# Working off the experts of a mixture-of-experts layer in an order found on the chip

## The edit

Each expert gets a place from 0 to 31. Experts 0, 1 and 2 keep places 0, 1 and 2. The other 29 are ranked by a key, 64 times the item count less the expert's number; with q the rank from the lightest (0) to the heaviest (28), the place is 31 - (8q mod 29). So the lightest is last, and going on by one place moves 11 ranks on, modulo 29. The ranking is done on VectorE with two small matmuls that spread a diagonal over all rows. The first item of each place and the slot offsets come from comparisons of places instead of from a fixed triangle, and one more table (place_i, the expert at each place) tells SyncE which expert's weights to load. The table's readers wait for both tables.

```diff
@@ SyncE: load_later_expert, moe_loads @@
                 ended = sp.value_load(n0_i[0:1, bass.ds(e - (NBUF - 1), 1)], min_val=1, max_val=MAX_ITEMS)
+                expert = sp.value_load(place_i[0:1, bass.ds(e, 1)], min_val=NBUF, max_val=NE - 1)
                 sp.wait_ge(m["up"], ended)
-                w1e = m_w1[l][bass.ds(e, 1), :, :].rearrange("a (p k) n -> p (a k) n", k=KD)
+                w1e = m_w1[l][bass.ds(expert, 1), :, :].rearrange("a (p k) n -> p (a k) n", k=KD)
...
-                sp.wait_ge(m["tables"], 1)
+                sp.wait_ge(m["tables"], 2)
@@ VectorE: moe_dve @@
                 then(v.tensor_scalar(cn[0:NE, 1:2], cn[0:NE, 1:2], 1.0, None, ALU.add))
+                dve.wait_ge(own_made, 1)
+                then(v.scalar_tensor_tensor(key[0:NE, :], cn[0:NE, 1:2], key_scale[0:NE, :], key_base[0:NE, :],
+                                            ALU.mult, ALU.add))
+                v.tensor_scalar(diag, ident[0:NE, 0:NE], key[0:NE, :], None, ALU.mult).then_inc(lists_in, 1)
                 v.tensor_copy(cntb[0:NE, :], cn[0:NE, 1:2].to_broadcast([NE, P])).then_inc(lists_in, 1)
+                dve.wait_ge(lists_out, 4 * l + 2)
+                then(v.tensor_scalar(above, ps[6][0:NE, 128:128 + NE], key[0:NE, :], None, ALU.is_gt))
+                then(v.tensor_reduce(order[0:NE, :], above, AX, ALU.add))
+                then(v.tensor_scalar(stride[0:NE, :], order[0:NE, :], -8.0, 224.0, ALU.mult, ALU.add))
+                then(v.tensor_scalar(wrapped[:, 0:7], wraps[0:NE, :], stride[0:NE, :], None, ALU.is_le))
+                then(v.tensor_reduce(place[0:NE, :], wrapped[:, 0:7], AX, ALU.add))
+                then(v.scalar_tensor_tensor(order[0:NE, :], order[0:NE, :], 8.0, place_base[0:NE, :], ALU.mult, ALU.add))
+                then(v.scalar_tensor_tensor(place[0:NE, :], place[0:NE, :], 29.0, order[0:NE, :], ALU.mult, ALU.add))
+                v.tensor_scalar(diag, ident[0:NE, 0:NE], place[0:NE, :], None, ALU.mult).then_inc(lists_in, 1)
+                then(v.tensor_scalar(starts, iota_p[0:NE, :], place[0:NE, :], None, ALU.is_gt))
+                then(v.tensor_scalar(there, iota_p[0:NE, 0:NE], place[0:NE, :], None, ALU.is_equal))
+                dve.wait_ge(lists_out, 4 * l + 3)
+                v.tensor_scalar(behind, ps[6][0:NE, 192:192 + NE], place[0:NE, :], float(CAP), ALU.is_gt, ALU.mult)\
+                    .then_inc(lists_in, 1)
...
-                dve.wait_ge(lists_out, 2 * l + 2)
+                dve.wait_ge(lists_out, 4 * l + 4)
+                v.tensor_copy(place_i[0:1, :], ps[6][0:1, 48:48 + NE]).then_inc(m["tables"], 1)
@@ TensorE: moe_pe @@
-                pe.wait_ge(lists_in, 2 * l + 2)
-                mm(ps[6][0:1, 8:8 + NE + 1], cn[0:NE, 1:2], tri[0:NE, 0:NE + 1], start=True, stop=True)
-                mm(ranks, cntb[0:NE, :], tri_cap[:, :].unsqueeze(1).to_broadcast([NE, NT, NE]),
+                for i, at in enumerate((128, 192)):
+                    pe.wait_ge(lists_in, 5 * l + 2 + 2 * i)
+                    mm(ps[6][0:NE, at:at + NE], ones[0:NE, 0:NE], diag, start=True, stop=True).then_inc(lists_out, 1)
+                pe.wait_ge(lists_in, 5 * l + 5)
+                mm(ps[6][0:1, 8:8 + NE + 1], cn[0:NE, 1:2], starts, start=True, stop=True)
+                mm(ps[6][0:1, 48:48 + NE], expert_no[0:NE, :], there, start=True, stop=True)
+                mm(ranks, cntb[0:NE, :], behind.unsqueeze(1).to_broadcast([NE, NT, NE]),
                    start=False, stop=True).then_inc(lists_out, 1)
```

More of the change, by code:

```diff
@@ L165, in trunk @@
         cmp_n = route(EXTRA + 1)
+        diag, above, wrapped, behind = (cand.rearrange("p t n -> p (t n)")[0:NE, i * NE:(i + 1) * NE] for i in range(4))
+        starts = el.rearrange("p t n -> p (t n)")[0:NE, 0:NE + 1]
+        there = el.rearrange("p t n -> p (t n)")[0:NE, 2 * NE:3 * NE]
         at[0] = POS0 + 2 * T
@@ L174, in trunk @@
         gw = col[:, 40:44]
+        key, order, stride, place = (col[:, 44 + i:45 + i] for i in range(4))
         w12 = sb("w12", [P, 8])
@@ L206, in trunk @@
         tri = sb("tri", [P, P])
-        tri_cap = sb("tri_cap", [NE, NE])
         tri_in = sb("tri_in", [P, P])
@@ L214, in trunk @@
         thr = sb("thr", [P, EXTRA + 1])
+        place_i = sb("place_i", [1, NE], I32)
+        iota_p = sb("iota_p", [P, NE + 1])
+        wraps = sb("wraps", [P, 7])
+        own = sb("own", [P, 4])
+        expert_no, key_scale, key_base, place_base = (own[:, i:i + 1] for i in range(4))
         ps_four = [ctx.enter_context(nc.psum_tensor(f"ps{i}", [P, 4 * COL], F32)) for i in range(2)]
@@ L275, in trunk @@
         end_moved = sem("end_moved")
+        own_made = sem("own_made")
         lists_in = sem("lists_in")
@@ L395, in load_later_expert @@
                 ended = sp.value_load(n0_i[0:1, bass.ds(e - (NBUF - 1), 1)], min_val=1, max_val=MAX_ITEMS)
+                expert = sp.value_load(place_i[0:1, bass.ds(e, 1)], min_val=NBUF, max_val=NE - 1)
                 sp.wait_ge(m["up"], ended)
-                w1e = m_w1[l][bass.ds(e, 1), :, :].rearrange("a (p k) n -> p (a k) n", k=KD)
-                w3e = m_w3[l][bass.ds(e, 1), :, :].rearrange("a (p k) n -> p (a k) n", k=KD)
-                w2e = m_w2[l][bass.ds(e, 1), :, :].rearrange("a (p c) n -> p (a c) n", c=KE)
+                w1e = m_w1[l][bass.ds(expert, 1), :, :].rearrange("a (p k) n -> p (a k) n", k=KD)
+                w3e = m_w3[l][bass.ds(expert, 1), :, :].rearrange("a (p k) n -> p (a k) n", k=KD)
+                w2e = m_w2[l][bass.ds(expert, 1), :, :].rearrange("a (p c) n -> p (a c) n", c=KE)
                 sp.dma_start(w1_sb[s], w1e).then_inc(m["w13"][s], 16)
@@ L466, in _ @@
             make(g.memset(tri[:, :], 1.0))
-            make(g.memset(tri_cap[:, :], float(CAP)))
             make(g.memset(tri_in[:, :], 1.0))
@@ L478, in _ @@
                         allow_small_or_imprecise_dtypes=True))
+            make(g.iota(iota_p[:, :], pattern=[[1, NE + 1]], base=0, channel_multiplier=0,
+                        allow_small_or_imprecise_dtypes=True))
+            make(g.iota(wraps[:, :], pattern=[[29, 7]], base=29, channel_multiplier=0,
+                        allow_small_or_imprecise_dtypes=True))
+            make(g.iota(expert_no, pattern=[[0, 1]], base=0, channel_multiplier=1,
+                        allow_small_or_imprecise_dtypes=True))
             make(g.iota(pos_i[:, 0:1], pattern=[[0, 1]], base=0, channel_multiplier=1))
@@ L489, in _ @@
                             pattern=[[1, P]], channel_multiplier=-1).then_inc(const_ready, 1)
-            g.affine_select(out=tri_cap[:, :], in_=tri_cap[:, :], compare_op=ALU.is_ge, fill=0.0, base=-1,
-                            pattern=[[1, NE]], channel_multiplier=-1).then_inc(const_ready, 1)
             g.affine_select(out=tri_in[:, :], in_=tri_in[:, :], compare_op=ALU.is_ge, fill=0.0, base=0,
@@ L514, in item_tables @@
                 m = moe[l]
-                pool.wait_ge(lists_in, 2 * l + 1)
+                pool.wait_ge(lists_in, 5 * l + 1)
                 for i in range(2):
@@ L639, in moe_act @@
                 a.activation(dexp, dexp, ACT.Exp).then_inc(route_exp, 1)
-                act.wait_ge(m["tables"], 1)
+                act.wait_ge(m["tables"], 2)
                 total = act.value_load(n0_i[0:1, NE:NE + 1], min_val=1, max_val=MAX_ITEMS)
@@ L654, in _ @@
             act.dma_start(gain[:, :], a_norm[0].partition_broadcast(P)).then_inc(norm["a"]["gain"], 16)
-            act.wait_ge(const_ready, 6)
+            act.wait_ge(const_ready, 5)
             a.activation(junk[:, 0:1], eps[:, :], ACT.Sqrt).then_inc(act_step, 1)
@@ L882, in moe_dve @@
                 v.tensor_tensor(dexp, m2, m1, ALU.subtract).then_inc(route_exp_in, 1)
-                dve.wait_ge(lists_out, 2 * l + 1)
+                dve.wait_ge(lists_out, 4 * l + 1)
                 then(v.tensor_copy(cn[0:NE, 0:1], ps[6][0:NE, 0:1]))
@@ L1014, in router_blocks @@
                 logits_of(NT - 1)
-            dve.wait_ge(const_ready, 6)
+            dve.wait_ge(const_ready, 5)
             then(v.tensor_scalar(pos_i[:, 0:1], pos_i[:, 0:1], CAP - 1, None, ALU.bitwise_and))
@@ L1051, in _ @@
                             split_lo(1 - j, 2 * r + j + 1)
+            then(v.tensor_scalar(key_scale, expert_no, float(NBUF), 64.0, ALU.is_ge, ALU.mult))
+            then(v.tensor_scalar(place_base, expert_no, float(NBUF), None, ALU.is_lt))
+            then(v.scalar_tensor_tensor(key_base, place_base, -1e6, expert_no, ALU.mult, ALU.subtract))
+            then(v.tensor_scalar(stride, expert_no, -7.0, -39.0, ALU.mult, ALU.add))
+            then(v.tensor_tensor(place_base, place_base, stride, ALU.mult))
+            v.tensor_scalar(place_base, place_base, 1.0, -193.0, ALU.mult, ALU.add).then_inc(own_made, 1)
             dve.wait_ge(wst_done, 3)
@@ L1377, in moe_pe @@
                 keep_busy(7, 24)
-                pe.wait_ge(lists_in, 2 * l + 1)
+                pe.wait_ge(lists_in, 5 * l + 1)
```

(4 more changed lines are left out.)

## The program it belongs to

```python
def hierarchical_moe(h, w_group, b_group, w_expert, b_expert, w1, w3, w2):
    ...
    g_sel = jnp.argmax(g_logits, axis=-1).astype(jnp.int32)      # one group of 8 experts
    ...
    top_p, top_i = lax.top_k(e_prob, TOP_K)                      # two experts in it
    top_p = top_p / jnp.sum(top_p, axis=-1, keepdims=True)
    weights = g_w * top_p
    ...
        hid = jax.nn.silu(xb @ w1[e]) * (xb @ w3[e])
        return hid @ w2[e]
    ...
    out = jnp.zeros((T + 1, D), ys.dtype).at[tok_buf].add(ys)[:T]
```

## Baseline

| what | before |
|---|---|
| median of 3 runs | 1609.67 us |
| the profiled execution's own time | 1607.09 us |
| its span | 1605.2 us |
| mean granted TensorE clock, share of full speed | 0.972 |
| PE busy | 1481.4 us (92%) |
| HBM read | 458.15 MB |
| idle of PE before line 1429, ended by a DMA of expert weights | 76.0 us |
| share of the chain that ended last: PE / DMA of expert weights | 78% / 17% |

### Its profile

How to read it: one execution, slowest core, us unless ns; L and a number is a source line. 1 busy time by engine, 2 the same in 40 slices (tenths; PEclk the granted TensorE clock), 3 DMA queues, 4 the chain that set the end, 5 groups by cost and what they waited for, 6 DMA issues and landing times.

```text
span 1605.2 us, 45462 instructions
## 1 busy us (share of the span) xinstructions
PE 1481.4 (92%) x18877; PEld 1003.0 (62%) x18878; DVE 978.0 (61%) x2082; ACT 472.1 (29%) x796; POOL 25.7 (2%) x63
## 2 busy tenths in 40 slices
PE   8999999999999899987999999989999999967667
PEld 6888888855555455544778864568655555534334
DVE  5347642477777677764733567844777778754445
ACT  6442221422222122211642554524122222211111
POOL 3000000000000000000000000000000000000000
PEclk9999999999999999998999999999999999998889
DMA  6321323989999999999323122245899997999995
GB/s 222 113 105 53 105 105 111 388 358 429 430 426 430 427 429 403 429 428 422 98 81 106 66 92 80 76 176 238 346 427 430 428 403 289 407 429 429 428 428 220
DMA packets 55481, 461.11 MB, mean 287 GB/s; under 512 B 4496, under 2 KB 4640, under 8 KB 30848
## 3 DMA queue, kind: packets, MB, share of 16 engines
q1 hardware_dynamic: 51728, 453.00, 68.4%
q10 hardware_dynamic: 2192, 4.23, 0.8%
q0 software_dynamic: 1504, 3.07, 0.7%
HBM read 458.15 MB, written 2.13 MB: 287 GB/s over the span
## 4 chain that ended last, share of the span: by engine, by line
PE 78%; DMA 17%; DVE 3%; issue 2%; ACT 0%; SPq 0%; DVEq 0%; ACTq 0%
PE ps L1429 18%; DMA EB<-in_m_w 17%; PE ps L1273 10%; PE ps L1275 9%; PE ps L1274 9%; PE ps L1418 8%; PE ps L1439 8%; PE ps L1401 5%; PE ps L1644 2%; PE ps L1679 1%; PE ps L1698 1%; PE ps L1713 1%; PE ps L1531 1%; PE ps L1269 1%; PE ps L1335 1%
## 5 line engine op out<-in xcount | busy, mean ns | idle before, releaser
L1429 PE MATMUL ps<-EB,SCR 128*32 128x256 f32 x6016 | 371.9, 403 | 89.6 <-DMA EB<-in_m_w 76.0
L1429 PEld LDWEIGHTS ps<-EB,SCR 128*32 128x32 f32 x6016 | 197.6, 116 | 256.2 <-issue 130.2
L957 DVE TENSOR_TENSOR X<-X,ps 128x1024 f32 x188 | 221.1, 1218 | 28.6 <-PE ps L1401 28.6
L1275 PE MATMUL ps<-EB_r 128*128 128x512 f32 x512 | 200.4, 391 | 0.0
L1418 PE MATMUL ps<-H,SCR 128*32 128x256 f32 x3072 | 185.7, 382 | 0.0
L948 DVE TENSOR_TENSOR SCR<-SCR,ps 128x128 f32<-128x128 f32 x94 | 36.9, 393 | 236.8 <-ACT SCR L648 236.6
L1439 PE MATMUL ps<-EB,SCR 128*32 128x256 f32 x3008 | 179.5, 379 | 0.0
L651 ACT ACTIVATE SCR_r<-ps,SCR 128x256 f32 x94 | 44.5, 473 | 445.5 <-PE ps L1439 445.5
L1439 PEld LDWEIGHTS ps<-EB,SCR 128*32 128x32 f32 x3008 | 97.8, 110 | 64.5
L1274 PE MATMUL ps<-EB_r 128*128 128x512 f32 x352 | 138.0, 392 | 0.0
L1418 PEld LDWEIGHTS ps<-H,SCR 128*32 128x32 f32 x3072 | 90.0, 109 | 62.4 <-issue 0.2
(11 more groups left out here) (252 smaller groups left out, 1655.5 us busy)
## 6 DMA issues: line engine op xcount, KB each, us to landing
EB<-in_m_w SPq DMA_DIRECT2D x192, 2048.0 KB, 22.8
EB<-in_a_w_in SPq DMA_DIRECT2D x7, 2048.0 KB, 8.0
EB<-in_a_w_out SPq DMA_DIRECT2D x4, 2048.0 KB, 7.7
EB<-in_kv_w SPq DMA_DIRECT2D x4, 2048.0 KB, 14.8
EB<-in_b_w_qg SPq DMA_DIRECT2D x4, 2048.0 KB, 8.1
EB<-in_b_w_out SPq DMA_DIRECT2D x2, 2048.0 KB, 9.7
X<-in_x SPq DMA_DIRECT2D x4, 512.0 KB, 7.0
EB<-in_a_w_in SPq DMA_DIRECT2D x4, 512.0 KB, 9.8
```

The source lines that it names most:

```text
L957: add = v.tensor_tensor(X_t, X_t, moved[1][:, :, t, :], ALU.add)
L1275: return mm(o, left[1], right[0], start=False, stop=stop)
L1429: last = mm(ps[0][g * CAP:(g + 1) * CAP, 0:2 * P].rearrange("p (w n) -> p w n", w=2), xT[:, k, :], w13_sb[s][:, :, k, g * P:(g + 1) * P], ...
```

## Timing with the edit

New time over old: 0.9888, so faster.

The kernel with the change took 1589.03 us (median of 4 runs, 1588.12 to 1590.44), the kernel before 1607.68 us on the same chip (median of 4, 1603.69 to 1609.88). The ratio is 0.9888, 95% interval 0.9868 to 0.9908: 1.1% faster. The profiled execution took 1588.12 us with a span of 1586.4 us, 18.8 us less than the 1605.2 us before. Mean granted TensorE clock 0.979 (0.972 before), PE busy 1478.3 us, HBM read 458.15 MB as before. The idle of TensorE before an up product that a transfer of expert weights ended went from 76.0 to 54.9 us.

What follows compares the result with a forecast made beforehand. Both MoE stages were taken as bound by weight transfers, not TensorE. The sum was 1609.7 - 15 - 3 - 8 + 6.5, about 1590 us, 8 times in 10 between 1582 and 1602.

Steps and rivals of the forecast that it cites:

- Transfers stopped in the second MoE: Second MoE, 1280 to 1360 us: weight transfers lose some 16 us while heavy experts hold three buffers; mixing returns some 15.
- The same in the first MoE: First MoE, after its start: about 4 us of transfer time lost inside; mixing light and heavy experts returns 3.
- A one-item expert last: End of the second MoE: the last expert's two up products start 8.3 us apart; with one item, 8 us go.
- The ranking: Before each MoE's first item: 13 small VectorE operations and a TensorE trip add 3.3 us a layer, 6.5 in all.
- The strongest rival forecast: Transfers stop as often, only the tail's 8 us return, ranking costs 5 us a layer: 1612 us; within 0.3% had 0.07.

## Looking back

### Why the prediction was right, and where its terms were off

The prediction was 1590 us and the measured time is 1589.03 us: 18.6 us gained where 19.7 were forecast. The main cause is the one it named. Both MoE stages read 32 experts of 6.29 MB, 14.7 us each at 429 GB/s, and one item of 32 tokens takes TensorE 8.3 us. So TensorE works longer on an expert of two or three items than its transfer takes, and shorter on one of one item. Counted from the up products between the loads, in number order the second MoE had ten of its eleven heavy experts (two or three items) that are loaded behind the routing among numbers 4 to 15; three buffers were held, the transfers fell to 286 GB/s in one 40 us window while TensorE was full, and afterwards TensorE got only one item per 14.7 us from the one-item experts 16 to 30. With light and heavy mixed the transfers run at 428 GB/s through both, and the stretch from the first load behind the routing to the last weights fell from 448.1 to 430.7 us, where 425.3 are needed at full rate. Two runs show that it is the mixing: with the full ranking but the old order the kernel took 1616.24 us and the hole was back (287 GB/s), and with the same ranking and the same light last expert but heavy experts first it took 1660.97 us (the kernel before took 1603.91 us in that set of runs).

Point by point:

- *Transfers stopped in the second MoE, 15 us forecast back.* 17.4 us came back. The term was read off two windows that together lost 16 us; the window behind them (1360 to 1400 us) stood at 410 GB/s and had lost 1.8 us too.
- *The same in the first MoE, 3 us forecast.* 2.1 us (430.2 to 428.1 us). Its thirteen heavy experts were already spread over the numbers 3 to 23, so there was little to get.
- *A one-item expert last, 8 us forecast.* The time from the last weights to the end fell from 24.5 to 17.6 us, 6.9 us. The step took all of the second item's 8.3 us as gained; but the last expert was then held up, by about 1 us, by what stood ahead of it and not by its weights: the two items of the expert at place 29, the first of them at 5.35 instead of 3.66 us behind a wait, the one item at place 30, and the dummy products, without a gap between them. With heavy experts first, where TensorE waited for the last weights, 16.1 us were left instead of 17.6. This term lives on the order ahead of it: with the last two experts merely swapped in number order, the last up product came only 2.9 us earlier, since the two-item expert, now last but one, had to wait for its weights until 14.7 us before the last ones; the median of that run was 0.5 us below number order, which is within its scatter.
- *The ranking, 3.3 us a layer forecast, 6.5 us in all.* It measured 5.9 and 2.9 us, together 8.8. The chain of 13 small operations and its trip to TensorE were sized about right: the product that makes the table came 4.4 us behind the token counts' product instead of 1.6, so 2.8 us more in each layer. The miss is what the sum had no term for, TensorE's clock. In the first MoE the engine now waits 1.78 us between the ranking's two small products, the granted clock behind it was 0.50, and the ten dummy products (20 records) that took 2.50 us took 4.63; from the table's product to the first up product it was 10.9 us instead of 7.8, 3.1 us more, of which 0.1 are one more small product. In the second MoE the kernel before already ran most of these products at the low level (granted clock 0.50 from 1121 to 1124 us; 4.01 us, and 4.02 after), so nothing was added there. With the wait filled by twelve dummy products the clock was 1.00 and that stretch was 7.9 us in both layers; but the filling was 1.0 us longer than the wait, so the whole distance fell by only 1.9 and 0.5 us. That is one run, and its time (1585.19 us, 0.9883 of the kernel before) does not stand out from the changed kernel's 0.9888. The Trainium skill ("TensorE: Matmul & The Clock Gate", Part 1, the HAM clock gate) has it that the throttled clock is the default and that activity releases it; the trace agrees, with 0.50 behind the wait and 1.00 with the wait filled. About 1.5 us of the first MoE's delay were absorbed before the second routing, which offset part of the term.
- *The strongest rival forecast: the mixed order stops the transfers as often as the old one, and the time is 1612 us.* It did not happen. Three buffers were enough for this pattern: no window from 1160 to 1560 us is under 428 GB/s. TensorE's clock did fall in its waits, as the rival had it (0.87 and 0.91 in two windows), at no cost to the transfers.

So three terms promised too much (the end by 1.1, the first MoE by 0.9, the ranking by 2.3 us) and one too little (the second MoE by 2.4 us), and 1.2 us came back outside all of them. The mechanism was the one forecast; that the sum lies within 1 us of the measured time is luck, and finer than the 6 us over which the executions of the kernel before scatter.

How much further the order could go is bounded: of the 430.7 us some 5.4 us remain in which the transfers stop, over 3 of them at the start of the stage, where experts 0, 1 and 2 are fixed: from the first load behind the routing to the next expert's it is 17.9 us (1138.1 to 1156.0) where a transfer needs 14.7. Another choice there was not tried.

### What to carry to other kernels

Where work comes in pieces with a fixed transfer and a varying computation, compare both per piece. If some pieces are bound one way and some the other, their order decides, and few buffers average only over neighbours: mix them. Sorting by size is not a safe order: heavy first was the slowest of those run (1661 us against 1616 us by number and 1589 us mixed; light first was not run). Read the possible gain as the time in which the bounding resource stood still, and count what finding the order adds ahead of the first piece, with the clock of an engine that is left waiting for it.

### What the runs showed of the hardware that was not expected

The 2 MB transfers kept 428 to 429 GB/s through 400 us (1160 to 1560 us) with their addresses read from a table, as long as a buffer was free. The Trainium skill ("HBM Reference", Specifications) gives about 425 GB/s for a core that streams alone, and the trace agrees to within 1%.
